# Differential attention: squared sum, reciprocal and factor of two token blocks made together, behind both blocks' exponentials

## The chip, the cores and the metric

The kernel runs on one core of one Trainium2 chip. The metric is the device time of one execution in microseconds (us); the time before is the median of three runs. TensorE (PE) does the matrix products and transpositions, VectorE (DVE) and ScalarE (ACT) the elementwise work, GpSimd (POOL) a few powers and sums, SyncE (SP) issues the loads.

## What is computed

A trunk of four layers over 512 tokens of width 1024: differential attention, a convolution module, a pooling mixer, and differential attention again, each followed by a SwiGLU feed-forward part and two layer norms. The change lies in the attention of layers 0 and 3, which the reference writes as

```python
# one block of 128 queries, 8 heads, 2 maps per head of 64 columns
s = jnp.einsum('bqhmd,bkhmd->bhmqk', q_blk, k).astype(jnp.float32) * scale
s = jnp.where(causal, s, -1e30)
p = jax.nn.softmax(s, axis=-1)
a = p[:, :, 0] - lam_full * p[:, :, 1]
o = jnp.einsum('bhqk,bkhe->bqhe', a.astype(v.dtype), v)
...
o = _rms_norm(o, subln_g) * (1.0 - lambda_init)
return o.reshape(B, S, N_HEADS * 2 * HEAD_DIM) @ wo
```

Both maps of a head have a softmax of their own. The kernel does not divide them: since the result goes through an RMS norm, it forms e0 - lambda * (d0 / d1) * e1, where e0 and e1 are the unnormalised exponentials and d0 and d1 their row sums, and adds a multiple of d0 squared to the mean square in place of the norm's epsilon.

## The kernel before

Each engine has a program of its own, and semaphores join them; the order of the work on each engine is the order in which the code stands. Matrix products are made from numbers split into a high and a low part (`exact`: three products), which keeps TensorE at work nearly throughout.

In attention, after the values (`v`), the code of every engine walks over heads. A **step** is one head j with its four blocks c = 0 to 3 of 128 tokens, of which block c looks at (c+1)*128 keys. Step 0 and step 1 are written out, steps 2 to 5 are a hardware loop of two passes with two steps each, and heads y = 6 and z = 7 are written out by hand, mixed with the beginning of the output product (`wo`). So each attention layer has eight heads, and the kernel has two such layers.

For a head the engines hand the work on in this way:

- TensorE, `scores(j, c)`: eight score products (L1840) and two that add the causal mask (L1844), into one of two pairs of banks, c odd or even. It waits until the exponentials of block c-2 are done.
- VectorE, `head_max(j, c)`: the negated row maxima (L1162).
- ScalarE, `exps(j, c)`: two exponentials with their row sums into `den` (L844, each followed by a read of the accumulator); the second raises `exp_done`.
- VectorE, `combine(j, c)`: `eps_den` from d0 squared (L1168), `rden` = 1/d1 (L1170), `coef` = d0 * (1/d1) * -lambda (L1171), each on one element per partition, then `diff` (L1173), the difference of the maps, which raises `diff_done`. `link` makes VectorE wait for its own previous result, counted by `dve_step` (PER counts in one pass of the loop).
- TensorE, `turn_diff(j, c)`: transposes `diff` (L1853), when `diff_done` says so and the bank has been emptied; ScalarE, `turned(j, c)`: copies it out as `diffT` (L851); TensorE, `values(j, c)`: the product with the values (L1868).
- For the head before: ScalarE `square` (L856), VectorE `mean_square` (L1178), GpSimd the power -1/2, VectorE `norm_head` (L1182), TensorE `turn_head` (L1875), ScalarE `out_head`.

Between these TensorE does the products of the next head's keys and queries (`unit`, in four parts each, L1534 to L1536), whose results VectorE turns by the rotary tables (`rope_first`, `rope_second`, L1189 to L1199), and in the last two heads the first products of `wo` (`part`, the same three lines). The order on TensorE around the first two blocks is, in a step,

```python
scores(j, 0, it)
unit(key, it, 0)
scores(j, 1, it)
unit(key, it, 1)
unit(key, it, 2)
if j:
    turn_head(j - 1, it)
turn_diff(j, 0, it)
scores(j, 2, it)
turn_diff(j, 1, it)
```

For head y it is the same without `turn_head`. For head z no `unit` is left: scores(z,0), scores(z,1), turn_diff(y,3), half a `part`, values(y,3), turn_diff(z,0), scores(z,2), turn_diff(z,1), scores(z,3), values(z,0), values(z,1), and then a wait for the exponentials of block 2 ahead of `part(0, 2)`, which takes over their bank.

On VectorE, `head_max(j, 0)` and `head_max(j, 1)` stand ahead of both combines, in every head. `split_w` makes the low part of a weight (L992), `chunk` that of an activation (L996).

Of the kernel before, what the change touches and what calls it, by code (L numbers as in the profile page):

```python
# [22 lines left out]
P = 128  # L23
KD = D // P
TB = SEQ // P
BANK = 512
HEADS, HD = 8, 64
# [7 lines left out]
EPS = 1e-5  # L35
# [158 lines left out]
def build(nc, x, wqkv, wo, lam, pw1, cln_g, cln_b, pw2, pw2_b, pool_w, pool_b, pool_s, w13, w2, g1, b1, g2, b2,  # L194
          columns, constants, bands, turns, out):
    f32, f32r, bf16 = mybir.dt.float32, mybir.dt.float32r, mybir.dt.bfloat16
    ALU, ACT, AX = mybir.AluOpType, mybir.ActivationFunctionType, mybir.AxisListType
# [4 lines left out]
    def sb(name, shape, dt=f32):  # L202
        return ctx.enter_context(nc.sbuf_tensor(name, shape, dt))

    def sem(name):
        return ctx.enter_context(nc.semaphore(name))
# [3 lines left out]
    prob = sb("prob", [P, 2, 2, SEQ])  # L210
    diff = sb("diff", [P, 2, SEQ])
# [30 lines left out]
    neg_lam = sb("neg_lam", [P, 2])  # L242
# [11 lines left out]
    den = sb("den", [P, 2, 2])  # L254
    rden = sb("rden", [P, 2, 2])
    eps_den = sb("eps_den", [P, 2, TB])
    o_sq = sb("o_sq", [P, TB])
    coef = sb("coef", [P, 2])
# [54 lines left out]
    s_ready, max_done, exp_done, diff_done = sem("s_ready"), sem("max_done"), sem("exp_done"), sem("diff_done")  # L313
# [30 lines left out]
    def chunks_before(i, stage):  # L344

        n = 0
        for j in range(i + 1):
            if j == i and stage != "down":
                return n
            if MIXER[j % 3] == "attention":  # L350
                n += KD
            if j < i:
                n += FC
        return n
# [624 lines left out]
    def _(dve):  # L979
        steps = [0]  # L980

        def link(ins, it=None, per=0):

            steps[0] += 1
            ins.then_inc(dve_step, 1)
            dve.wait_ge(dve_step, steps[0] if it is None else it * per + steps[0])

        def split_w(u, it=None):

            r = u % RING  # L990
            dve.wait_ge(w_hi_done, (0 if it is None else it * RING) + (u + 1))
            nc.vector.tensor_tensor(weight_lo(u), raw[:, r, :], weight_hi(u).bitcast(f32), ALU.subtract).then_inc(w_lo_done, 1)  # L992
# [149 lines left out]
        for i in range(DEPTH):  # L1142
            mixer = MIXER[i % 3]
            if mixer == "attention":
# [5 lines left out]
                    gains()  # L1150
                    dve.wait_ge(cst_loaded, 16)
                u0, H0, j3 = unit0[i, "qk"], heads, i // 3
                PER = 2 * (4 * 2 + 2)

                def at(it, n, base):
                    return base if it is None else it * (2 * n) + base

                def head_max(j, c, it):
                    k = TB * (H0 + j) + c
                    dve.wait_ge(s_ready, at(it, TB, k + 1))  # L1160
                    src = ps[:, S_BANK + 2 * (c % 2):S_BANK + 2 * (c % 2) + 2, 0:(c + 1) * P]
                    nc.vector.tensor_reduce(neg_max[:, c % 2, :], src, AX.X, ALU.max, negate=True).then_inc(max_done, 1)  # L1162

                def combine(j, c, it):

                    dve.wait_ge(exp_done, at(it, TB, TB * (H0 + j) + c + 1))
                    par, w = c % 2, (c + 1) * P
                    nc.vector.scalar_tensor_tensor(eps_den[:, j % 2, c:c + 1], den[:, par, 0:1], 2 * HD * EPS, den[:, par, 0:1],  # L1168
                                                   ALU.mult, ALU.mult)
                    link(nc.vector.reciprocal(rden[:, par, 1:2], den[:, par, 1:2]), it, PER)  # L1170
                    link(nc.vector.scalar_tensor_tensor(coef[:, par:par + 1], den[:, par, 0:1], rden[:, par, 1:2],  # L1171
                                                        neg_lam[:, j3:j3 + 1], ALU.mult, ALU.mult), it, PER)
                    nc.vector.scalar_tensor_tensor(diff[:, par, 0:w], prob[:, par, 1, 0:w], coef[:, par:par + 1],  # L1173
                                                   prob[:, par, 0, 0:w], ALU.mult, ALU.add).then_inc(diff_done, 1)

                def mean_square(j, it):
                    dve.wait_ge(o_squared, at(it, 1, H0 + j + 1))
                    nc.vector.tensor_tensor(o_ms[:, :], o_sq[:, :], eps_den[:, j % 2, :], ALU.add).then_inc(o_ms_done, 1)  # L1178

                def norm_head(j, it):  # L1180
                    dve.wait_ge(o_rstd_done, at(it, 1, H0 + j + 1))
                    nc.vector.tensor_tensor(o_nat[:, :, :], ps[:, o_bank(j), :].rearrange("p (t n) -> p t n", t=TB),  # L1182
                                            o_rstd[:, :].unsqueeze(2).to_broadcast([P, TB, P]), ALU.mult).then_inc(o_normed, 1)

                def rope_first(r, it=None):

                    s, scale = r % 2, HD ** -0.5 if r % 2 == 0 else 1.0
                    dve.wait_ge(w_used, (0 if it is None else it * RING) + (u0 + r + 1))
                    nc.vector.scalar_tensor_tensor(mix_scratch[:, s, :], ps[:, s, :], scale, cst[:, C_COS:C_COS + SEQ],  # L1189
                                                   ALU.mult, ALU.mult)  # L1190
                    nc.vector.stream_shuffle(rope_scratch[:, s, :], ps[:, s, :], rope_lanes).then_inc(rope_taken, 1)

                def rope_second(r, it=None):

                    s, par, scale = r % 2, r // 2 % 2, HD ** -0.5 if r % 2 == 0 else 1.0
                    dve.wait_ge(rope_taken, at(it, 2, 2 * H0 + r + 1))
                    link(nc.vector.scalar_tensor_tensor(qkT[:, par, s, :], rope_scratch[:, s, :], scale, cst[:, C_SIN:C_SIN + SEQ],
                                                        ALU.mult, ALU.mult), it, PER)
                    nc.vector.tensor_tensor(qkT[:, par, s, :], qkT[:, par, s, :], mix_scratch[:, s, :], ALU.add).then_inc(roped, 1)  # L1199

                def step(j, it=None):
                    if j:
                        mean_square(j - 1, it)
                    head_max(j, 0, it)
                    head_max(j, 1, it)
                    if j:
                        norm_head(j - 1, it)
                    combine(j, 0, it)
                    combine(j, 1, it)
                    split_w(u0 + 2 * j + 3 + LEAD, it)  # L1210
                    head_max(j, 2, it)
                    head_max(j, 3, it)
                    split_w(u0 + 2 * j + 4 + LEAD, it)
                    combine(j, 2, it)
                    combine(j, 3, it)
                    for r in (3, 4):
                        rope_first(2 * j + r, it)
                        rope_second(2 * j + r, it)

                for r in range(3):  # L1220
                    split_w(u0 + r + LEAD)
                    rope_first(r)
                    rope_second(r)
                step(0)
                step(1)
                before = steps[0]
                with dve.Fori(0, HEADS // 2 - 2) as it:
                    step(2, it)
                    step(3, it)
                assert steps[0] - before == PER  # L1230
                steps[0] = before + PER * (HEADS // 2 - 2)
                w0, a0, y = unit0[i, "wo"], chunks_before(i, "wo"), HEADS - 2
                z = y + 1

                def chunk(c):
                    split_a(hid[:, oT0 + c * SEQ:oT0 + (c + 1) * SEQ], c % RING, a0 + c + 1)
# [1 line left out]
                head_max(y, 0, None)  # L1238
                head_max(y, 1, None)
                mean_square(y - 1, None)  # L1240
                combine(y, 0, None)
                combine(y, 1, None)
                norm_head(y - 1, None)
                head_max(y, 2, None)
                chunk(0)
# [4 lines left out]
                combine(y, 3, None)  # L1250
                head_max(z, 0, None)
                head_max(z, 1, None)
                combine(z, 0, None)
                combine(z, 1, None)
                chunk(1)
                mean_square(y, None)
                head_max(z, 2, None)
# [950 lines left out]
```

## Time and profile before

| | before |
|---|---|
| runs, us | 2112.12, 2112.46, 2113.73 |
| median, us | 2112.46 |
| profiled execution, us | 2113.74 |
| its span, us | 2111.9 |
| granted TensorE clock | 0.999 of full speed (2.4 GHz) |
| busy: PE, PEld, DVE, ACT, POOL | 99%, 88%, 71%, 43%, 28% |
| chain of work that ended last | PE 95%, DVE 3%, ACT 1%, issue 1% |

The time of an execution is its span and some 1.8 us around it. The attention heads take 75 to 209 us in layer 0 and 1579 to 1713 us in layer 3. PEld is TensorE's loading of weights, which overlaps its products. In the rows of the timeline the first column is the start, the second the time taken; what stands in brackets is the idle time of the engine ahead of the instruction and what ended it.

### The profile page before, as it was taken

To read this page: it belongs to the slowest core of one execution; us is meant where nothing else is said; L and a number is where in the kernel's file an instruction comes from. 1 tells how busy PE (TensorE), PEld (TensorE's weight loads), DVE (VectorE), ACT (ScalarE), POOL (GpSimd) and SP (SyncE) were. 2 spreads that over 40 slices of the span, in tenths; PEclk is the share of its full clock that TensorE was granted. 3 is DMA by queue.
4 is the path that set the end of the run, shared out by engine and by line. 5 is a ranking of instruction groups with operands and counts; after the bars stand their busy time and mean duration, and the time that the engine had idled before them with its cause. 6 is when DMAs were issued, how large, how long until landed. Compare 5 with 4: busy or idle time off the path is not lost.

```text
span 2111.9 us, 37387 instructions
## 1 busy us (share of the span) xinstructions
PE 2094.0 (99%) x14305; PEld 1849.5 (88%) x14305; DVE 1498.2 (71%) x2105; ACT 915.5 (43%) x1662; POOL 582.4 (28%) x403
## 2 busy tenths in 40 slices
PE   9999999999999999999999999999999999999998
PEld 7777899998888689999888999988877778999987
DVE  3688688884379979888535888853638878888634
ACT  3455444453355134444323454442335454444422
POOL 0000156650030004666300366610000002666200
PEclk9999999999999999999999999999999999999999
DMA  6211333333333023333522234332322122344321
GB/s 219 68 53 46 103 102 104 101 102 128 99 110 100 23 70 110 101 101 108 179 94 70 81 101 112 109 122 98 107 83 61 60 81 70 101 112 109 126 93 60
DMA packets 256804, 204.65 MB, mean 97 GB/s; under 512 B 6272, under 2 KB 235776, under 8 KB 256656
## 3 DMA queue, kind: packets, MB, share of 16 engines
q1 hardware_dynamic: 252976, 189.42, 30.1%
q0 software_dynamic: 3680, 13.17, 1.9%
q8 instruction: 103, 1.69, 0.3%
q14 instruction: 45, 0.37, 0.1%
HBM read 200.47 MB, written 2.10 MB: 96 GB/s over the span
## 4 chain that ended last, share of the span: by engine, by line
PE 95%; DVE 3%; ACT 1%; issue 1%; DMA 0%; POOL 0%; DVEq 0%; POOLq 0%; SPq 0%; ACTq 0%
PE ps L1534 17%; PE ps L1536 17%; PE ps L1535 17%; PE ps L1613 12%; PE ps L1614 12%; PE ps L1615 12%; PE ps L1840 2%; DVE hid L1294 2%; PE ps L1868 2%; PE ps L1655 1%; PE ps L1853 1%; PE ps L1844 1%; PE ps L1875 0%; PE ps L1666 0%; DMA raw<-in_w 0%
## 5 line engine op out<-in xcount | busy, mean ns | idle before, releaser
L992 DVE TENSOR_TENSOR w_lo<-raw,w_hi 128x1024 fp32r<-128x1024 f32 x188 | 233.5, 1248 | 314.7 <-ACT w_hi L612 313.8
L1613 PE MATMUL ps<-t_hi,w_hi 128*128 128x256 f32 x1216 | 344.3, 283 | 0.0
L1614 PE MATMUL ps<-t_lo,w_hi 128*128 128x256 f32 x1216 | 344.1, 283 | 0.0
L1615 PE MATMUL ps<-t_hi,w_lo 128*128 128x256 f32 x1216 | 344.1, 283 | 0.0
L612 ACT ACTIVATE w_hi<-raw 128x1024 fp32r<-128x1024 f32 x188 | 195.5, 1056 | 342.5 <-PE ps L1536 333.4
L681 ACT ACTIVATE w_hi<-raw 128x512 fp32r<-128x512 f32 (+1 forms) x304 | 224.1, 737 | 264.3 <-PE ps L1615 249.3
L1534 PE MATMUL ps<-w_hi,a_hi 128*128 128x512 f32 x832 | 326.3, 392 | 0.2
L1536 PE MATMUL ps<-w_hi,a_lo 128*128 128x512 f32 x832 | 323.9, 389 | 0.0
L1535 PE MATMUL ps<-w_lo,a_hi 128*128 128x512 f32 x832 | 323.9, 389 | 0.0
L1445 DVE TENSOR_TENSOR w_lo<-raw,w_hi 128x512 fp32r<-128x512 f32 (+1 forms) x304 | 282.4, 930 | 49.8 <-ACT w_hi L681 49.7
L1613 PE MATMUL ps<-xT_hi,w_hi 128*128 128x256 f32 x912 | 258.2, 283 | 0.0
L1614 PE MATMUL ps<-xT_lo,w_hi 128*128 128x256 f32 x912 | 258.1, 283 | 0.0
L1615 PE MATMUL ps<-xT_hi,w_lo 128*128 128x256 f32 x912 | 258.1, 283 | 0.0
L1613 PEld LDWEIGHTS ps<-t_hi,w_hi 128*128 128x128 f32 x1216 | 233.4, 192 | 0.5 <-issue 0.2
L1614 PEld LDWEIGHTS ps<-t_lo,w_hi 128*128 128x128 f32 x1216 | 233.4, 192 | 0.2
L1615 PEld LDWEIGHTS ps<-t_hi,w_lo 128*128 128x128 f32 x1216 | 233.4, 192 | 0.0
L1534 PE MATMUL ps<-xT_hi,w_hi 128*128 128x512 f32 (+1 forms) x568 | 217.2, 382 | 0.4 <-issue 0.3
L1536 PE MATMUL ps<-xT_hi,w_lo 128*128 128x512 f32 (+1 forms) x568 | 210.1, 370 | 0.0
L1535 PE MATMUL ps<-xT_lo,w_hi 128*128 128x512 f32 (+1 forms) x568 | 209.2, 368 | 0.0
L598 POOL TENSOR_TENSOR rstd<-var_eps,neg_half 128x1 f32<-128x1 f32 x32 | 17.7, 552 | 626.7 <-DVE var_eps L1044 622.2
L549 POOL TENSOR_TENSOR raw<-raw 128x512 f32<-128x512 f32 x76 | 156.4, 2058 | 120.2 <-DMA raw<-in_w 120.2
L1536 PEld LDWEIGHTS ps<-w_hi,a_lo 128*128 128x128 f32 x832 | 156.2, 188 | 32.5
(175 smaller groups left out, 4145.7 us busy)
## 6 DMA issues: line engine op xcount, KB each, us to landing
raw<-in_w SPq DMA_DIRECT2D x264, 512.0 KB, 4.0
raw<-in_wqkv SPq DMA_DIRECT2D x48, 512.0 KB, 3.7
raw<-in_pw SPq DMA_DIRECT2D x24, 512.0 KB, 4.2
raw<-in_wo SPq DMA_DIRECT2D x16, 512.0 KB, 3.4
ln_gb<-in_g POOLq DMA_DIRECT2D x8, 512.0 KB, 4.1
ln_gb<-in_b POOLq DMA_DIRECT2D x8, 512.0 KB, 5.1
x_nat<-in_x SPq DMA_DIRECT2D x4, 512.0 KB, 6.1
out<-x_nat SPq DMA_DIRECT2D x3, 512.0 KB, 2.6
```

Of the source, the lines that this page charges most:

```text
L549: nc.gpsimd.tensor_tensor(low[:, 0:BANK], low[:, 0:BANK], low[:, BANK:2 * BANK], ALU.add).then_inc(form_sum, 1)
L612: nc.scalar.activation(weight_hi(u), raw[:, r, :], ACT.Copy).then_inc(w_hi_done, 1)
L681: nc.scalar.activation(to, src, ACT.Copy).then_inc(form_hi[g], 1)
L992: nc.vector.tensor_tensor(weight_lo(u), raw[:, r, :], weight_hi(u).bitcast(f32), ALU.subtract).then_inc(w_lo_done, 1)
L1294: nc.vector.scalar_tensor_tensor(dws[c], src, cols[:, w:w + 1], dws[c], ALU.mult, ALU.add).then_inc(chain_step[stream], 1)
L1445: nc.vector.tensor_tensor(to, src, hi.bitcast(f32), ALU.subtract).then_inc(form_lo[g], 1)
L1534: nc.tensor.matmul(dst, lhs[0], rhs[0], start=start, stop=False, skip_group_check=check)
L1535: nc.tensor.matmul(dst, lhs[0], rhs[1], start=False, stop=False, skip_group_check=check)
L1536: return nc.tensor.matmul(dst, lhs[1], rhs[0], start=False, stop=stop, skip_group_check=check)
L1613: ms = [nc.tensor.matmul(dst, hi[:, at], x_hi, start=k == 0 and f in ("A11", "S1", "S2"), stop=False, skip_group_check=True), nc.tensor.ma ...
L1614: nc.tensor.matmul(dst, hi[:, at], x_lo, start=False, stop=False, skip_group_check=True),
L1615: nc.tensor.matmul(dst, lo[:, at], x_hi, start=False, stop=k == 3, skip_group_check=True)]
```

## The change

A new function `combine_two(j, c)` takes the place of two calls of `combine`, for blocks 0 and 1 and for blocks 2 and 3 of the heads 0 to 5, and for blocks 0 and 1 of heads y and z. It waits once, for the exponentials of the second of the two blocks; then `eps_den`, `rden` and `coef` are made for both blocks by one instruction each, on two elements per partition; then the two `diff` follow, with a `diff_done` each. In `coef` the places of `rden` and `neg_lam` are exchanged, since the scalar operand now has to be the one that both blocks share. Blocks 2 and 3 of heads y and z still use `combine`. PER goes from 20 to 12.

```diff
-                PER = 2 * (4 * 2 + 2)
+                PER = 2 * (2 * 2 + 2)
...
+                def combine_two(j, c, it):
+
+                    dve.wait_ge(exp_done, at(it, TB, TB * (H0 + j) + c + 2))
+                    nc.vector.scalar_tensor_tensor(eps_den[:, j % 2, c:c + 2], den[:, :, 0], 2 * HD * EPS, den[:, :, 0],
+                                                   ALU.mult, ALU.mult)
+                    link(nc.vector.reciprocal(rden[:, :, 1], den[:, :, 1]), it, PER)
+                    link(nc.vector.scalar_tensor_tensor(coef[:, :], den[:, :, 0], neg_lam[:, j3:j3 + 1], rden[:, :, 1],
+                                                        ALU.mult, ALU.mult), it, PER)
+                    for par in range(2):
+                        w = (c + par + 1) * P
+                        nc.vector.scalar_tensor_tensor(diff[:, par, 0:w], prob[:, par, 1, 0:w], coef[:, par:par + 1],
+                                                       prob[:, par, 0, 0:w], ALU.mult, ALU.add).then_inc(diff_done, 1)
...
-                    combine(j, 0, it)
-                    combine(j, 1, it)
+                    combine_two(j, 0, it)
                     split_w(u0 + 2 * j + 3 + LEAD, it)
                     head_max(j, 2, it)
                     head_max(j, 3, it)
                     split_w(u0 + 2 * j + 4 + LEAD, it)
-                    combine(j, 2, it)
-                    combine(j, 3, it)
+                    combine_two(j, 2, it)
...
                 mean_square(y - 1, None)
-                combine(y, 0, None)
-                combine(y, 1, None)
+                combine_two(y, 0, None)
                 norm_head(y - 1, None)
...
                 head_max(z, 0, None)
                 head_max(z, 1, None)
-                combine(z, 0, None)
-                combine(z, 1, None)
+                combine_two(z, 0, None)
                 chunk(1)
```

The other four engines' programs are the same, instruction by instruction. On VectorE, the first two blocks of step 0, from the two row maxima on, before:

```order
L1162 TENSOR_REDUCE neg_max<-ps 128x2 x2
L1168 SCALAR_TENSOR_TENSOR eps_den<-den 128x1
L1170 RECIPROCAL rden<-den 128x1
L1171 SCALAR_TENSOR_TENSOR coef<-den,rden,neg_lam 128x1
L1173 SCALAR_TENSOR_TENSOR diff<-prob,coef 128x128
L1168 SCALAR_TENSOR_TENSOR eps_den<-den 128x1
L1170 RECIPROCAL rden<-den 128x1
L1171 SCALAR_TENSOR_TENSOR coef<-den,rden,neg_lam 128x1
L1173 SCALAR_TENSOR_TENSOR diff<-prob,coef 128x256
L992 TENSOR_TENSOR w_lo<-raw,w_hi 128x1024
```

and now:

```order
L1162 TENSOR_REDUCE neg_max<-ps 128x2 x2
L1179 SCALAR_TENSOR_TENSOR eps_den<-den 128x2
L1181 RECIPROCAL rden<-den 128x2
L1182 SCALAR_TENSOR_TENSOR coef<-den,neg_lam,rden 128x2
L1186 SCALAR_TENSOR_TENSOR diff<-prob,coef 128x128
L1186 SCALAR_TENSOR_TENSOR diff<-prob,coef 128x256
L992 TENSOR_TENSOR w_lo<-raw,w_hi 128x1024
```

Three small instructions are gone, and the first `diff` (128x128) now stands behind the wait for the second block's exponentials, which the second `eps_den` had before.

On VectorE, head z from its first combine to the row maxima of block 3, before:

```order
L1168 SCALAR_TENSOR_TENSOR eps_den<-den 128x1
L1170 RECIPROCAL rden<-den 128x1
L1171 SCALAR_TENSOR_TENSOR coef<-den,rden,neg_lam 128x1
L1173 SCALAR_TENSOR_TENSOR diff<-prob,coef 128x256
L996 TENSOR_TENSOR a_lo<-hid,a_hi 128x512
L1178 TENSOR_TENSOR o_ms<-o_sq,eps_den 128x4
L1162 TENSOR_REDUCE neg_max<-ps 128x2
L992 TENSOR_TENSOR w_lo<-raw,w_hi 128x1024
L1162 TENSOR_REDUCE neg_max<-ps 128x2
```

(four rows of block 0 like the first four stand ahead of these), and now:

```order
L1179 SCALAR_TENSOR_TENSOR eps_den<-den 128x2
L1181 RECIPROCAL rden<-den 128x2
L1182 SCALAR_TENSOR_TENSOR coef<-den,neg_lam,rden 128x2
L1186 SCALAR_TENSOR_TENSOR diff<-prob,coef 128x128
L1186 SCALAR_TENSOR_TENSOR diff<-prob,coef 128x256
L996 TENSOR_TENSOR a_lo<-hid,a_hi 128x512
L1191 TENSOR_TENSOR o_ms<-o_sq,eps_den 128x4
L1162 TENSOR_REDUCE neg_max<-ps 128x2
L992 TENSOR_TENSOR w_lo<-raw,w_hi 128x1024
L1162 TENSOR_REDUCE neg_max<-ps 128x2
```

What follows the pair is in the same order; the first block's `diff` has moved from ahead of the second block's wait to behind it.

## Rows read from the trace of the kernel before

**Rows 1.** The page, busy time, share of the span and instructions of an engine.

```profile
PE 2094.0 (99%) x14305; PEld 1849.5 (88%) x14305; DVE 1498.2 (71%) x2105; ACT 915.5 (43%) x1662; POOL 582.4 (28%) x403
```

**Rows 2.** TensorE's waits: waiting line, who ended it, us in total, times, longest.

```profile
PE ps L1840 <- DVE hid L1199: 0.9, 2, 0.5
...
PE ps L1853 <- ACT diffT L851: 0.7, 2, 0.4
...
PE ps L1868 <- ACT diffT L851: 0.3, 2, 0.2
```

**Rows 3.** VectorE's small instructions by line: ns shortest/median/longest, first and last start.

```profile
L1168 DVE SCALAR_TENSOR_TENSOR eps_den<-den x64: 148/153/161, 77.5 to 1713.0; 128x1 f32<-128x1 f32 x64
...
L1170 DVE RECIPROCAL rden<-den x64: 153/156/158, 77.5 to 1713.0; 128x1 f32<-128x1 f32 x64
...
L1171 DVE SCALAR_TENSOR_TENSOR coef<-den,rden,neg_lam x64: 219/220/222, 77.7 to 1713.2; 128x1 f32<-128x1 f32 x64
...
L1178 DVE TENSOR_TENSOR o_ms<-o_sq,eps_den x16: 153/161/165, 92.9 to 1721.9; 128x4 f32<-128x4 f32 x16
```

**Rows 4.** Timeline, step 0 of layer 0, blocks 0 and 1.

```profile
77.47 0.16 DVE L1168 SCALAR_TENSOR_TENSOR eps_den<-den 128x1 f32<-128x1 f32 x1 [0.28 <-ACT prob L844]
...
78.00 0.35 DVE L1173 SCALAR_TENSOR_TENSOR diff<-prob,coef 128x128 f32<-128x128 f32 x1
...
78.14 0.21 ACT L844 ACTIVATION_READ_ACCUMULATOR prob<-ps,neg_max 128x1 f32 x1
...
78.38 0.16 DVE L1168 SCALAR_TENSOR_TENSOR eps_den<-den 128x1 f32<-128x1 f32 x1
...
78.94 0.27 PE L1853 MATMUL ps<-cst,diff 128*128 128x128 f32 x1
```

**Rows 5.** Timeline, a step of the loop, blocks 0 and 1, then 2 and 3.

```profile
133.47 0.20 ACT L844 ACTIVATION_READ_ACCUMULATOR prob<-ps,neg_max 128x1 f32 x1
...
134.98 0.27 PE L1853 MATMUL ps<-cst,diff 128*128 128x128 f32 x1
...
140.28 0.20 ACT L844 ACTIVATION_READ_ACCUMULATOR prob<-ps,neg_max 128x1 f32 x1
...
142.46 0.49 PE L1853 MATMUL ps<-cst,diff 128*128 128x128 f32 x3
```

**Rows 6.** Timeline, head y of layer 0, blocks 0 and 1.

```profile
188.49 0.16 DVE L1168 SCALAR_TENSOR_TENSOR eps_den<-den 128x1 f32<-128x1 f32 x1
...
189.16 0.27 PE L1853 MATMUL ps<-cst,diff 128*128 128x128 f32 x1
```

**Rows 7.** Timeline, head y to z: a rotary result and the scores that wait for it.

```profile
196.86 0.69 DVE L1199 TENSOR_TENSOR hid<-hid,mix_gb 128x512 f32<-128x512 f32 x1
...
197.69 0.45 PE L1840 MATMUL ps<-hid 64*64 64x128 f32 x8 [0.45 <-DVE hid L1199]
```

**Rows 8.** Timeline, head z of layer 0, from block 1's combine to `part` and block 2.

```profile
201.34 0.16 DVE L1168 SCALAR_TENSOR_TENSOR eps_den<-den 128x1 f32<-128x1 f32 x1 [0.52 <-ACT prob L844]
...
201.45 0.27 PE L1853 MATMUL ps<-cst,diff 128*128 128x128 f32 x1
...
202.46 0.29 PE L1844 MATMUL ps<-mask_b,ident_b 128*128 128x128 bf16 x2
...
202.94 0.95 DVE L1162 TENSOR_REDUCE neg_max<-ps 128x2 f32<-128x768 f32 x1
...
204.96 0.20 ACT L844 ACTIVATION_READ_ACCUMULATOR prob<-ps,neg_max 128x1 f32 x1
...
205.22 0.49 PE L1534 MATMUL ps<-w_hi,a_hi 128*128 128x512 f32 x1
...
207.19 0.62 DVE L1173 SCALAR_TENSOR_TENSOR diff<-prob,coef 128x384 f32<-128x384 f32 x1
...
207.86 0.46 PEld L1853 LDWEIGHTS ps<-cst,diff 128*128 128x128 f32 x3
```

## The prediction, made before the changed kernel ran

> **What bounds the kernel now.** I read the busy shares first, then TensorE's waits, then the timeline of one step. TensorE is busy 99% of the span and VectorE 71% [rows 1], so what matters is whether TensorE waits, and for what. The view of its waits names three that belong to attention, each once per layer, together 0.9 + 0.7 + 0.3 = 1.9 us in 2111.9 [rows 2]: scores of head z waiting for the rotary result, a transposition and a value product waiting for ScalarE's copy. No line waits for `diff`. So VectorE's small instructions cost TensorE nothing today, and the question for every place is how late a `diff` may come before TensorE stands still. The readers should take from rows 4 to 8 the instant at which the two blocks' exponentials are done and the instant at which TensorE takes up L1853.
>
> **What the change removes.** Per pair it removes one eps_den, one rden and one coef: 153 + 156 + 220 = 529 ns of VectorE's busy time by the medians [rows 3]. Pairs: two in each of heads 0 to 5 and one in y and z, 14 per layer, 28 in all, so 28 x 0.529 = 14.8 us of VectorE's busy time. Since TensorE waits for none of it, I count the gain at nothing. What hides it is TensorE's own products; if that cover were gone, TensorE would have to show waits for DVE lines, and it shows 0.9 us of them, which lies behind an idle VectorE (the rotary work starts when the product is done, not when the combine is).
>
> **What two elements cost in place of one.** Nothing shows a 128x2 form of these. The nearest row is L1178, another small VectorE instruction on four elements per partition, 161 ns against 153 for L1168 on one [rows 3]. I take the three new instructions at the old lengths; one end is nothing added, the other is the price worked out below under the rivals.
>
> **What the change adds: a wait.** The first block's `diff` now comes behind the second block's exponentials. The duration of the path is read in step 0: eps_den starts at 77.47, diff at 78.00, so 0.53 us from the one to the other, and diff on 128x128 takes 0.35 [rows 4]. The second eps_den starts at 78.38, 0.03 after ScalarE's read of the accumulator ends (78.14 + 0.21 = 78.35); it was already waiting for the same exponentials. So, now, the first diff is done at 78.38 + 0.53 + 0.35 = 79.26. From a VectorE result to the TensorE instruction that waits for it: 196.86 + 0.69 = 197.55 to 197.69, 0.14 us [rows 7].
>
> *Step 0.* TensorE can start L1853 at 79.26 + 0.14 = 79.40 and started it at 78.94 [rows 4]: **0.46 us** of standing still.
>
> *Head y.* The second eps_den stands at 188.49, so the first diff is done at 189.37 and TensorE goes on at 189.51, in place of 189.16 [rows 6]: **0.35 us**. What lies between here and head z hangs on TensorE (the rotary work behind the unit's products, the scores behind the rotary work, rows 7), so it moves along, and no later wait takes the loss back.
>
> *Head z.* The second eps_den is at 201.34, the first diff done at 202.22, L1853 at 202.36 in place of 201.45 [rows 8]: 0.91 late. TensorE then goes through the scores of block 2. Their mask products, at 202.46 before, come at 203.37 and end at 203.66; VectorE's row maxima of block 2 started at 202.94, of which 0.16 was VectorE's own lateness (202.46 + 0.29 = 202.75, and 0.03 to hand over, as from ScalarE in rows 4). Now that lateness is covered, and they start at 203.69: 0.75 later. Some 0.4 us of the 0.91 would be taken back by the wait of the second transposition for ScalarE's copy (0.4 us in rows 2), but the maxima, the exponentials of block 2 and the wait of `part` for them are a second path beside it: those exponentials ended at 204.96 + 0.20 = 205.16 and `part` began at 205.22 [rows 8], with no slack to speak of. With the exponentials at 205.91 `part` begins at 205.97. The third path is VectorE itself: from 202.94 it has no idle time to the diff of block 2, which ended at 207.19 + 0.62 = 207.81, and TensorE's L1853 took it up at 207.86 [rows 8]; that moves by 0.75 too. I take **0.75 us**.
>
> *Heads 1 to 5.* Here `turn_head` stands ahead of the transposition, and this step decides most. The exponentials end at 133.47 + 0.20 = 133.67, so the first diff is done at 133.67 + 0.03 + 0.53 + 0.35 = 134.58, and TensorE can have it at 134.72; it starts L1853 at 134.98 [rows 5]. Slack 0.26 us, cost nothing. Five heads in two layers, ten places, all alike.
>
> *Blocks 2 and 3.* The exponentials of block 3 end at 140.48, the diff of block 2 (0.62, rows 8) at 140.48 + 0.03 + 0.53 + 0.62 = 141.66, usable at 141.80; TensorE takes it at 142.46 [rows 5]. Slack 0.66, cost nothing.
>
> *The second diff and what is queued behind it on VectorE.* It starts at most 0.35 after the first and ends under 0.5 after it, while TensorE has the scores of block 2 in between, 1.01 us from L1853 to the mask products [rows 8]. Behind it stand split_w or chunk, then the maxima of block 2, delayed by up to 0.35; in the places that stall TensorE's scores are later than that anyway, and elsewhere three instructions less make up for it. No DMA is issued by the moved code, and SP, GpSimd and ScalarE keep their order.
>
> **Sum.** 0.46 + 0.35 + 0.75 = 1.56 us per layer, 3.1 us for two, against the profiled execution's own 2113.74 (span 2111.9 and 1.84 around it): 2116.9. The median of the runs is 1.28 us below that execution; on it the sum is 2112.46 + 3.1 = **2115.6 us**, 0.15% slower. About 0.2% (4.2 us) is what a measurement of this kernel can tell from no change, so this counts as the same time.
>
> The hand-over of 0.14 could be 0.06 (from the exponentials to `part` it reads so, 205.16 to 205.22, rows 8), or by as much more, 0.2; times six places that is 0.5 us less or 0.4 more.
>
> **Rivals.**
>
> *A. Heads 1 to 5 stall too (slower).* The mechanism: the two-element forms, with strided operands and the two factors exchanged, or VectorE's link, take e us longer from eps_den to diff. Each of the six stalling places then costs e more, and the ten others cost e - 0.26. At e = 0.18 the sum is 3.1 + 1.1 = 4.2, the 0.2% bound: that is where it decides. At e = 0.38 it is 3.1 + 2.3 + 1.2 = 6.6, which gives 2119.1; at 0.5 it is 3.1 + 3.0 + 2.4 = 8.5, 2121.0. Against it speaks L1178 with its 8 ns more for four elements [rows 3]. For it: I have no row of these forms. Chance 0.18.
>
> *B. The stalls are largely taken back (same).* TensorE's ends are modelled, a queue of issued matmuls may cover some tenths, and in head z only the waiting transposition may count, 0.91 less the 0.4 it waited already, with the path through `part` shorter than I read it. Then the loss is between nothing and 2 us; in the middle 2113.5. Chance 0.15.
>
> *C. The time VectorE saves reaches TensorE (faster).* The price is bounded by TensorE's waits in attention, 1.9 us [rows 2]: 2110.6 at best, within 0.2%. To be faster by more, TensorE would have to be paced by VectorE in a way that its waits do not show; all 14.8 us would give 2097.7. Chance 0.02.
>
> The Trainium skill, "VectorE: DVE Perf Modes", section on the TRN2 errata, says that VectorE's instructions on SBUF pay a fixed extra latency each, so many small ones should become fewer large ones. The rows agree on the fixed cost (one element 153 ns, four 161, rows 3); by that rule alone the change is C with its 14.8 us, and by the rows that time lies on an engine that nobody waits for.
>
> **How the numbers follow.** The forecast itself (three places per layer stall, the others do not) has 0.65; in about a tenth of that the sum comes out over 4.2 us by hand-overs or by the spread of runs (1.6 us among three). Slower by over 0.2%: 0.18 + 0.06 = 0.24, less a little of A that stays below e = 0.18: 0.22. Faster: 0.02. Same: 0.76. The range: down to no change at all, 2112.5, which takes in all of B but its edge and the lower bound of the hand-over; up to A at e = 0.38, 2119.0.
>
> **What would show it.** Right: in the changed profile TensorE's waits name L1853 released by VectorE's diff, three times a layer, about 0.3 to 0.9 us each, in step 0, head y and head z; 128x2 rows near 150, 155 and 220 ns; VectorE's busy time down by some 15 us; `part` in head z waiting for the exponentials; steps of the loop as long as before. Wrong: waits for diff in all heads, or none at all, or the pace of a loop step changed in either direction.

## The result and the profile after

The changed kernel takes 2115.92 us (median of 20 runs, 2115.42 to 2117.58); the kernel before, in 20 runs beside it, 2112.87 us (2112.12 to 2115.33). The ratio is 1.0014, with a 95% interval of 1.0008 to 1.0020: 3.05 us slower, by the medians, where 3.1 us were forecast. That is 0.14%, below the 0.2% from which the prediction calls a time different, though the interval excludes that nothing changed. The profiled execution has a span of 2114.1 us and took 2115.92 us, which is its median.

The page of the changed kernel, busy time of the engines (to compare with rows 1):

```profile
PE 2094.3 (99%) x14305; PEld 1847.8 (87%) x14305; DVE 1486.8 (70%) x2021; ACT 916.1 (43%) x1662; POOL 581.0 (27%) x403
```

VectorE's busy time is down by 11.4 us and 84 instructions (28 pairs, three each), where 14.8 us were forecast; TensorE's is as before. Its waits in the changed kernel, the lines that belong to attention (columns: waiting line, who ended the wait, us in total, times, longest):

```profile
PE ps L1862 <- DVE diff L1186: 1.8, 4, 0.7
...
PE ps L1849 <- DVE hid L1212: 0.9, 2, 0.4
...
PE ps L1877 <- ACT diffT L851: 0.3, 2, 0.2
```

The code has moved down by 9 lines on TensorE, so L1862, L1849 and L1877 are L1853, L1840 and L1868 of [rows 2]. The first line is new; the wait of a transposition for ScalarE's copy, 0.7 us in two places in [rows 2], is gone. The list counts four waits where there are six, because it takes TensorE's products alone: in head y the product before ends, as modelled, 0.11 us ahead of the transposition (188.31 + 0.39 = 188.70 against 188.81), and the wait shows only at the weight load, as the timeline below has it. By line, VectorE's three instructions on two elements, with the ns shortest/median/longest, then the line of `diff` with who waited for it:

```profile
L1179 DVE SCALAR_TENSOR_TENSOR eps_den<-den x28: 160/161/163, 77.3 to 1706.7; 128x2 f32<-128x2 f32 x28
...
L1181 DVE RECIPROCAL rden<-den x28: 156/158/160, 77.4 to 1706.8; 128x2 f32<-128x2 f32 x28
...
L1182 DVE SCALAR_TENSOR_TENSOR coef<-den,neg_lam,rden x28: 220/221/223, 77.6 to 1707.0; 128x2 f32<-128x2 f32 x28
```

```profile
  PEld ps L1862: 4.1, 6
```

161, 158 and 221 ns stand against 153, 156 and 220 for one element [rows 3]. And six weight loads waited for `diff` (the last fence: who waited, us in all, times), three in each layer.

The timeline of the changed kernel in step 0 of layer 0, to compare with [rows 4]:

```profile
77.31 0.16 DVE L1179 SCALAR_TENSOR_TENSOR eps_den<-den 128x2 f32<-128x2 f32 x1 [1.19 <-ACT prob L844]
...
77.84 0.75 DVE L1186 SCALAR_TENSOR_TENSOR diff<-prob,coef 128x128 f32<-128x128 f32 x2
...
78.25 0.33 PE L1862 MATMUL ps<-cst,diff 128*128 128x128 f32 x1 [0.22 <-DVE diff L1186]
78.51 0.21 PEld L1849 LDWEIGHTS ps<-hid 64*64 64x64 f32 x8
```

This execution reached the heads 1.07 us earlier than the profiled one of before (its first loads came earlier: TensorE's first transpositions, which wait for them, end at 7.86 us against 9.38), so times are compared by their distances. From eps_den to diff it is 0.53 us, as in [rows 4]; the row of diff joins both differences. The first is done at 77.84 + 0.35 = 78.19, and TensorE starts at 78.25, 0.06 later.

The same pair in a step of the loop, where nothing waits:

```profile
133.09 0.16 DVE L1179 SCALAR_TENSOR_TENSOR eps_den<-den 128x2 f32<-128x2 f32 x1 [0.49 <-ACT prob L844]
...
133.62 0.75 DVE L1186 SCALAR_TENSOR_TENSOR diff<-prob,coef 128x128 f32<-128x128 f32 x2
...
134.37 0.27 PE L1862 MATMUL ps<-cst,diff 128*128 128x128 f32 x1
134.57 0.21 PEld L1849 LDWEIGHTS ps<-hid 64*64 64x64 f32 x8 [0.17 <-issue]
```

The diff is done at 133.97 and TensorE comes for it at 134.37. In head y and head z it comes first:

```profile
188.81 0.14 PEld L1862 LDWEIGHTS ps<-cst,diff 128*128 128x128 f32 x1 [0.54 <-DVE diff L1186]
```

```profile
201.98 0.33 PE L1862 MATMUL ps<-cst,diff 128*128 128x128 f32 x1 [0.67 <-DVE diff L1186]
...
203.05 0.29 PE L1853 MATMUL ps<-mask_b,ident_b 128*128 128x128 bf16 x2
...
203.37 0.96 DVE L1162 TENSOR_REDUCE neg_max<-ps 128x2 f32<-128x768 f32 x1 [0.38 <-PE ps L1853]
...
205.40 0.20 ACT L844 ACTIVATION_READ_ACCUMULATOR prob<-ps,neg_max 128x1 f32 x1
205.65 0.19 PEld L1543 LDWEIGHTS ps<-w_hi,a_hi 128*128 128x128 f32 x1 [0.32 <-ACT prob L844]
```

In [rows 8] VectorE came 0.15 us late to the maxima at 202.94; now it stands idle for 0.38 us ahead of them, and the first product of `part` waits 0.32 us for the exponentials of block 2.

How much later than in the kernel before each head's mask products of blocks 1 and 2 come (TensorE, by the start of the instruction, each trace less that of before), shows where the time goes; below, this difference of two starts is called the offset. Read from the timelines of both kernels:

| layer 0 | before | after | after - before |
|---|---|---|---|
| step 0, block 1 | 75.99 | 74.92 | -1.07 |
| step 0, block 2 | 79.95 | 79.32 | -0.63 |
| step 1, block 2 | 98.62 | 98.00 | -0.62 |
| step 5, block 2 | 173.37 | 172.75 | -0.62 |
| head y, block 1 | 186.22 | 185.60 | -0.62 |
| head y, block 2 | 190.16 | 189.88 | -0.28 |
| head z, block 1 | 198.89 | 198.59 | -0.30 |
| head z, block 2 | 202.46 | 203.05 | +0.59 |
| head z, block 3 | 204.46 | 204.51 | +0.05 |

Step 0 costs 0.44, steps 1 to 5 nothing within 0.01, head y 0.34, head z 0.89, of which 0.54 is back at block 3. But `part` begins at 205.65 against 205.22 [rows 8], +0.43 on an offset of -0.30: 0.73 of head z's loss stays.

Layer 3 repeats it. Its offset is +0.48 at block 1 of step 0 and +0.91 at block 2, +0.94 from step 1 to block 1 of head y, +1.27 at block 2 of head y, +1.26 at block 1 of head z, +2.14 and +1.60 at its blocks 2 and 3, and +1.98 at the first product of `part`. So the heads cost 1.52 us in layer 0 (from -1.07 to +0.45 behind `part`) and 1.50 in layer 3, 3.02 together.

### The profile page after: what moved, and what is told of

Its sections match the earlier page's. It is cut to its first block, busy times and chain, and to the rows that moved or that the text cites. A ratio compares the mean times of both kernels' runs of the same rounds, so it can differ in the third digit from the quotient of the medians.

```text
span 2114.1 us, 37271 instructions
## 1 busy us (share of the span) xinstructions
PE 2094.3 (99%) x14305; PEld 1847.8 (87%) x14305; DVE 1486.8 (70%) x2021; ACT 916.1 (43%) x1662; POOL 581.0 (27%) x403
## 4 chain that ended last, share of the span: by engine, by line
PE 92%; DVE 5%; ACT 1%; issue 1%; DMA 0%; POOL 0%; DVEq 0%; SPq 0%; POOLq 0%; ACTq 0%
PE ps L1543 17%; PE ps L1545 16%; PE ps L1544 16%; PE ps L1622 12%; PE ps L1623 12%; PE ps L1624 12%; PE ps L1849 2%; DVE hid L1303 2%; PE ps L1877 1%; PE ps L1664 1%; PE ps L1862 1%; ACT prob L844 1%; PE ps L1853 1%; DVE x_nat L1035 0%; DVE x_nat L1053 0%
## 5 line engine op out<-in xcount | busy, mean ns | idle before, releaser
L1543 PEld LDWEIGHTS ps<-w_hi,a_hi 128*128 128x128 f32 x832 | 156.3, 188 | 33.2 <-issue 0.9
```

What stands on the lines that cost most here:

```text
L1543: nc.tensor.matmul(dst, lhs[0], rhs[0], start=start, stop=False, skip_group_check=check)
```

## Experiments

All ratios are to runs of the kernel before on the same chip; the intervals are 95%.

### Where in the heads the loss lies

**The middle heads alone.** The first pair of step 0, of head y and of head z is made by two single combines, the other 22 pairs together:

```diff
-                    combine_two(j, 0, it)
+                    if j == 0:
+                        combine(j, 0, it)
+                        combine(j, 1, it)
+                    else:
+                        combine_two(j, 0, it)
...
-                combine_two(y, 0, None)
+                combine(y, 0, None)
+                combine(y, 1, None)
...
-                combine_two(z, 0, None)
+                combine(z, 0, None)
+                combine(z, 1, None)
```

> Twenty-two of the 28 pairs are made by combine_two: both pairs of heads 1 to 5 and the second pair of step 0; the first pairs of step 0, head y and head z go back to two single combines. Theory (the loss is three waits per layer for the first diff; VectorE's saved time reaches nobody): the time of the kernel before, 2112.9 us, within 0.5 us, and no wait of TensorE for diff in its trace, though VectorE's busy time is down by 22 x 0.53 = 11.7 us. Rival A (the paired form itself or the later first diff costs something in every head): about 2 us or more over before. Rival C (VectorE's saved time reaches TensorE): under 2112 us.

2112.55 us against 2113.24, ratio 0.9997 (0.9988 to 1.0007). TensorE's waits name no diff, as before, and the wait for ScalarE's copy is back as in [rows 2] (L1868 is the transposition in this kernel):

```profile
PE ps L1868 <- ACT diffT L851: 0.7, 2, 0.4
```

VectorE is busy 1490.0 us, 8.2 less than before. So pairs cost nothing in the middle heads, and VectorE's time buys nothing that this measurement can tell: 0.69 us by the medians, with an interval that reaches from 2.5 us faster to 1.5 us slower. The trace is sharper: from the first head to the last the mask products keep their offset within 0.02 us, -0.82 to -0.80 in layer 0 and -1.03 to -1.02 in layer 3, so the pairs neither cost nor gave back anything there.

**The three places alone.** PER stays 20, and all other pairs are single:

```diff
-                    combine(j, 0, it)
-                    combine(j, 1, it)
+                    if j == 0:
+                        combine_two(j, 0, it)
+                    else:
+                        combine(j, 0, it)
+                        combine(j, 1, it)
...
-                combine(y, 0, None)
-                combine(y, 1, None)
+                combine_two(y, 0, None)
...
-                combine(z, 0, None)
-                combine(z, 1, None)
+                combine_two(z, 0, None)
```

> Only the first pairs of step 0, head y and head z are made by combine_two, 6 of the 28; all others are single. Theory: the whole loss of the change, +3.0 us over before (0.44 + 0.32 + 0.73 per layer), 2115.9 us, with TensorE waiting for diff three times per layer. If the loss were spread over the heads, 6 of 28 pairs would give +0.7 us; if part of it came from the middle heads, something between.

2116.03 us, ratio 1.0013 (1.0004 to 1.0023), +2.8 us: all of the loss, from 6 of 28 pairs, with the same entry of waits as the changed kernel:

```profile
PE ps L1867 <- DVE diff L1186: 1.8, 4, 0.7
```

**Head z alone.**

```diff
-                combine(z, 0, None)
-                combine(z, 1, None)
+                combine_two(z, 0, None)
```

> The kernel before with one pair per layer made by combine_two: the first pair of head z. Theory: head z's term alone, 0.73 us per layer, +1.5 us, and TensorE's wait for diff in its trace is followed by a wait of the first product of part for ScalarE's exponentials. If head z's 0.9 us stall were all that counted: +1.8; if only the second transposition counted (rival B): +0.9 or less.

2114.40 us against 2112.75, ratio 1.0007 (0.9998 to 1.0016), +1.65 us by the medians. The interval alone does not tell it from no change; the trace has the mechanism, and its mask products keep the offset of -1.06 us up to block 1 of head z, then stand at -0.19 at block 2 (202.27) and -0.72 at block 3 (203.74), the steps of 0.88 and back by 0.54 that the changed kernel has. `part` waits as forecast:

```profile
202.60 0.96 DVE L1162 TENSOR_REDUCE neg_max<-ps 128x2 f32<-128x768 f32 x1 [0.38 <-PE ps L1856]
...
204.62 0.20 ACT L844 ACTIVATION_READ_ACCUMULATOR prob<-ps,neg_max 128x1 f32 x1
204.87 0.19 PEld L1546 LDWEIGHTS ps<-w_hi,a_hi 128*128 128x128 f32 x1 [0.32 <-ACT prob L844]
```

204.87 against 205.22 is -0.35 on an offset of -1.06: 0.71 us; layer 3 has 0.73.

### Whether it is the wait or the form

**The wait alone.** The kernel before, single instructions, with the wait for both blocks' exponentials ahead of the first combine of each of the 28 pairs:

```diff
-                def combine(j, c, it):
+                def combine(j, c, it, both=False):
 
-                    dve.wait_ge(exp_done, at(it, TB, TB * (H0 + j) + c + 1))
+                    dve.wait_ge(exp_done, at(it, TB, TB * (H0 + j) + c + 1 + both))
...
-                    combine(j, 0, it)
+                    combine(j, 0, it, True)
```

> The kernel before with nothing but the wait moved: in each of the 14 pairs per layer the first combine already waits for the exponentials of the second block; all instructions stay single, none is saved. Theory (the wait alone makes the loss, the form on two elements costs and gives nothing): first diff 0.53 + 0.35 us after the second block's exponentials as in the changed kernel, so +3.0 us again, 2115.9 us; the second diff comes 0.5 us later than in the changed kernel and still behind TensorE's scores, so it adds nothing, except that in head z VectorE's queue ahead of the maxima of block 2 is 0.5 us longer (it had about 0.38 us idle there in the changed kernel), up to 0.15 us more per layer. Rival A (the two-element forms are what costs): near before, 2112.9 us.

2116.22 us, ratio 1.0014 (1.0005 to 1.0024), +3.0 us, with VectorE as busy as before:

```profile
PE 2094.5 (99%) x14305; PEld 1848.0 (87%) x14305; DVE 1499.4 (71%) x2105; ACT 916.3 (43%) x1662; POOL 584.3 (28%) x403
```

The moved wait is the whole loss; making one instruction of two adds and takes back nothing that this measurement can tell. By the positions this kernel loses 1.58 and 1.56 us in the heads of the two layers, 0.06 more in each than the changed one, all of it in head z.

### Whether cover is what is missing

**Cover in step 0 and head y.** One of the eight groups of three products of a unit goes ahead of the first transposition, and head z's first pair is single. The code that lets `unit` take a range of groups is left out here:

```diff
+                    else:
+                        unit(key, it, range(6, 7))
                     turn_diff(j, 0, it)
...
-                    unit(key, it, 3)
+                    unit(key, it, 3 if j else range(7, 8))
...
                 unit(2 * z + 1, None, 1)
+                unit(2 * z + 1, None, range(4, 5))
                 turn_diff(y, 0, None)
...
-                unit(2 * z + 1, None, 2)
+                unit(2 * z + 1, None, range(5, 6))
```

> The changed kernel with two of the three places given cover on TensorE: in step 0 and in head y one of eight groups of three products of the running unit (about 0.69 us) is moved from behind the scores to ahead of the first turn_diff; head z's first pair is made by two single combines. Theory (a first diff costs only where TensorE has nothing else to do until it comes): all three waits vanish and nothing takes their place, since blocks 2 and 3 of step 0 have 0.5 us or more of slack: the time of before, 2112.9 us, within 0.5. If the moved work only shifts the wait to the transposition of block 2 or elsewhere, up to 0.9 us more. If the cause is not the missing cover, 2115.9 less head z's 1.5 = 2114.4 us.

2113.57 us against 2113.24, ratio 1.0001 (0.9992 to 1.0010). None of TensorE's products waits for diff, and the first diffs of the places are waited for by nobody. In step 0 VectorE is as late as in the changed kernel, but TensorE has products to do:

```profile
78.31 0.75 DVE L1186 SCALAR_TENSOR_TENSOR diff<-prob,coef 128x128 f32<-128x128 f32 x2
78.34 0.39 PE L1544 MATMUL ps<-xT_hi,w_hi 128*128 128x512 f32 x1
78.56 0.39 PE L1545 MATMUL ps<-xT_lo,w_hi 128*128 128x512 f32 x1
78.79 0.39 PE L1546 MATMUL ps<-xT_hi,w_lo 128*128 128x512 f32 x1
```

The mask products of step 0's block 2 come 0.68 us later (offset -0.60 before them, +0.08 at them), which is the moved group, and in step 1 they are at -0.56. The moved products bring one short wait of their own, which the list of the products does not have: in step 0 the scores of blocks 2 and 3 come 0.68 us later, with all that follows from them on the other engines, and the weight load for block 2's diff waits, once in each layer.

```profile
85.76 0.31 PEld L1863 LDWEIGHTS ps<-cst,diff 128*128 128x128 f32 x3 [0.23 <-DVE diff L1186]
```

Step 0 falls back by 0.04 us with it, and head y by 0.06 to 0.07, 0.2 us for both layers where the uncovered places cost 1.5. So 26 of the 28 pairs, all but head z's first in each layer, can be made together at no cost that can be told.

### How much slack the middle heads have

The next four are the changed kernel with the reciprocal made more than once, in blocks 0 and 1 of heads 1 to 5 (ten places), and PER raised to match:

```diff
-                    link(nc.vector.reciprocal(rden[:, :, 1], den[:, :, 1]), it, PER)
+                    for _ in range(1 + more):
+                        link(nc.vector.reciprocal(rden[:, :, 1], den[:, :, 1]), it, PER)
...
-                    combine_two(j, 0, it)
+                    combine_two(j, 0, it, 1 if j else 0)
```

One more:

> The changed kernel with the reciprocal made once more (a linked instruction, about 0.19 us) ahead of coef in the first pair of heads 1 to 5: the first diff comes 0.19 us later in ten places. Its trace shows the first diff of a loop step done at 133.97 and TensorE going on with the scores of block 2 at 134.57, which with the 0.32 us that stalled places show from the diff's end to those scores leaves a slack of 0.28. Theory (a cost only beyond the slack): nothing, 2115.9 us. If the heads were at their limit, ten times 0.19 = 1.9 us more, 2117.8.

2115.79 us against 2112.87, ratio 1.0014 (1.0005 to 1.0023), the changed kernel's. In its trace these diffs come 0.20 us later and the mask products keep their offset through heads 1 to 5. Three more:

> The same with three more reciprocals, 0.57 us. Theory: 0.57 - 0.28 = 0.29 us in ten places, 2.9 us, 2118.8 us, and TensorE waiting for diff in 16 places in its trace. If VectorE's time as such counted: 5.7 us, 2121.6. If the heads of the loop are hidden wholly: 2115.9.

2118.99 us, ratio 1.0027 (1.0016 to 1.0037), 3.1 us over the changed kernel. The waits of the ten places show in the positions: from step 0's block 2 (78.77, offset -1.18) to head y's block 1 (186.42, +0.20) layer 0 falls back by 1.38 us over five heads, 0.28 each (1.43 us in layer 3). Within a head it is 0.31 at block 2's mask products, of which 0.03 is back by the next head. The list of TensorE's own waits has the same 1.8 us for diff as without them; by VectorE's line, with the weight loads, there are the 16 waits that were expected:

```profile
  PEld ps L1863: 7.3, 16
  PE ps L1863: 1.8, 4
```

Six more:

> The same with six more, 1.15 us. Theory: 1.15 - 0.28 = 0.87 us in ten places, 8.7 us, 2124.6 us. The slope between three and six, if the slack is all there is: 5.8 us for 30 x 0.19 = 5.7 us of instructions, one for one; a lower slope would show that later slack takes part of it back.

2124.72 us, ratio 1.0056 (1.0043 to 1.0070), 8.8 us over the changed kernel; the waits are now

```profile
PE ps L1863 <- DVE diff L1187: 8.7, 14, 0.7
```

and one step reads

```profile
135.25 1.36 DVE L1182 RECIPROCAL rden<-den 128x2 f32<-128x2 f32 x7
```

seven reciprocals in 1.36 us, each starting 0.20 after the one before. From three to six it is 5.7 us by the medians for 30 instructions of 0.20, 6.0 us: one for one, as near as can be told. In the positions of layer 0 a head falls back by 0.88 us in place of 0.28, which is 0.60 for three instructions. Three reciprocals behind the diffs, in place of ahead of them:

```diff
                     combine_two(j, 0, it)
+                    for _ in range(3 if j else 0):
+                        link(nc.vector.reciprocal(rden[:, :, 1], den[:, :, 1]), it, PER)
```

> The changed kernel with the same three reciprocals (0.57 us in ten places), but behind the two diffs. Theory (only what stands ahead of the first diff counts; behind it VectorE has idle time ahead of the maxima of blocks 2 and 3): nothing, 2115.9 us. If what counts is VectorE's total load, the same as with the three ahead.

2116.14 us, ratio 1.0015 (1.0006 to 1.0024): 0.2 us over the changed kernel, within what can be told, where the same instructions ahead of the first diff cost 3.1.

### The three places under more load

The changed kernel with three more reciprocals in the six places that stall, and none in the others:

```diff
-                    combine_two(j, 0, it)
+                    combine_two(j, 0, it, 0 if j else 3)
...
-                combine_two(y, 0, None)
+                combine_two(y, 0, None, 3)
...
-                combine_two(z, 0, None)
+                combine_two(z, 0, None, 3)
```

> The changed kernel with three more reciprocals (0.57 us) ahead of coef in the first pairs of step 0, head y and head z, six places in all, none elsewhere. Theory (these places have no slack left): 6 x 0.57 = 3.4 us more than the changed kernel, 2119.3 us; in ten places of the middle heads the same instructions cost 2.9 us or so, 0.3 each in place of 0.57. If the stalls in the three places are partly taken back later, under 2.5 us more.

2120.33 us against 2112.75 (5 runs), ratio 1.0034 (1.0021 to 1.0048): 7.6 us over before, 4.4 over the changed kernel and 1 us more than expected. In its trace step 0 costs 1.03 us (0.44 + 0.59), head y 0.94 (0.34 + 0.60), and head z 1.49 at block 2 and 0.95 at block 3 (0.89 + 0.59 and 0.35 + 0.60); so the places behave as expected, and TensorE's waits for diff are

```profile
PE ps L1863 <- DVE diff L1187: 5.6, 6, 1.3
```

The expected 2119.3 lies inside the interval, 2117.2 to 2122.9 us, so the 1 us may be spread. What can be said besides is that the heads' rows do not hold it: the trace is 6.8 us longer than that of before, with the first mask product 0.10 us later, but that trace of before was itself 1.0 us over the median of these runs, and it reached the heads later than nearly all others. A later start in most of these few runs would make it up; that was not tested.

## Why the prediction was right, point by point

**What bounds the kernel.** TensorE's waits, not VectorE's share, were the right view. Thirty more instructions in ten places, 0.20 us of VectorE's time each, cost 3.1 us or nothing that can be told, by whether they stand ahead of the first diff or behind both. That is the prediction's first step, shown.

**The removal counted at nothing.** Right within 0.12%: the middle heads alone save 8.2 us of VectorE's time and give a ratio of 0.9997 (0.9988 to 1.0007). The estimate of VectorE's busy time, 14.8 us, was too large: 11.4 us went. Busy time counts overlapping instructions once (eps_den and rden start 0.08 us apart and last 0.16 each, 2.2 us for 28 pairs), and the new eps_den is 8 ns longer (0.2 us); that explains 2.4 of the 3.4 us. The other 1 us is within what two traces of the same VectorE instructions differ by, 1498.2 us before and 1499.4 with the wait alone moved. The sum does not use it.

**Two elements in place of one.** Taken at nothing; measured 8, 2 and 1 ns, and 0.53 us from eps_den to diff as before. The row of four elements was the right neighbour.

**Step 0.** Forecast 0.46, measured 0.44. **Head y.** Forecast 0.35, measured 0.34. The terms of the hand-over inside them are off in a way that cancels: the transposition starts 0.06 us behind the diff and not 0.14 (the 0.14 of [rows 7] belongs to scores), but when it has waited, the scores behind it start 0.26 after it in place of 0.20.

**Head z.** Forecast 0.75, measured 0.73 at `part`. The path was as drawn: 0.89 late at the mask products, VectorE's lateness of 0.15 covered, `part` released by the exponentials. Rival B named the right thing, that the second transposition takes back what it waited before (0.54 of the 0.89), and the second path through `part` kept it from counting.

**Heads 1 to 5.** Forecast slack 0.26, cost nothing; measured 0.00 in the positions. The slack by the experiments: with three instructions more, 0.60 us, the mask products of a head fall back by 0.31 and the next head by 0.28, so the slack is 0.29 to 0.32; one instruction of 0.20 costs nothing. The step of the prediction that decided most is confirmed to some hundredths.

**Blocks 2 and 3.** Forecast slack 0.66, cost nothing. That forecast has 0.80 us from the end of block 2's diff to the transposition; in the loop of the changed kernel it is 0.79, and the pairs there cost nothing in the middle heads alone.

**Sum.** 0.44 + 0.34 + 0.73 = 1.51 us per layer, 3.0 for two, against 3.05 by the medians. Between the trace of before and that of after the span grows by 2.2 only, since the first lost 1.07 us ahead of the heads: 3.0 less 1.07 is 1.95, and 0.2 us more is lost in places outside the heads that the change does not touch. The prediction put its sum on the median as well and so was not misled. The median of before was 2112.46 us in its three runs and 2112.87 in twenty, so the forecast of 2115.6 us stands 0.3 below the measured 2115.92.

**The rivals.** A is refuted by the middle heads alone and by the form's rows; its threshold of 0.26 us was near the 0.29 to 0.32 that the extra instructions show. B, between nothing and 2 us, is refuted as to its size by the positions (3.02 us in the two layers; the interval of the runs alone, 1.7 to 4.2 us, would reach into it), not as to its mechanism. C did not happen: in the middle heads alone nothing was gained in the positions. The Trainium skill, "VectorE: DVE Perf Modes", section on the TRN2 errata, gives VectorE's instructions on SBUF a fixed extra latency each, and the rows agree: a reciprocal of two elements takes 158 ns, of one 156. The fewer instructions did free VectorE; the time of the kernel was elsewhere.

## What to carry to other kernels

When two small steps are joined, the first one's result waits for the second one's input. Look for every place where the consumer comes for the first result, not only the repeated one: here the loop had 0.3 us of slack and lost nothing, and three places per layer, at the first head and in the hand-written tail, had none and made up the whole loss. Where the consumer can be given other work ahead of it (here 0.7 us, for a diff that came 0.45 late or less), the joining costs next to nothing; but it gained nothing either, since the engine that it relieves was not the one waited for.

## What the runs showed of the hardware that I had not expected

A wait of TensorE can show more or less than it costs, by the list that one reads: the list of waits of the products has four for diff and 1.8 us, the one by VectorE's line has six at the weight loads and 4.1 us, and the time lost is 3.0 us. In head y the weight load stands idle for 0.54 us and the scores behind it come 0.34 late. The distances between instructions in two traces gave the right numbers; neither list did.

Executions of programs that are the same up to the heads reach the first mask product between 1.6 us earlier and 0.1 us later than the profiled execution of before (75.99 there, 74.92 in the changed kernel, 74.38 with three reciprocals more). That range is over half of what this change costs, and one trace beside another must be set off against it.
